# Placing the further expert blocks of a mixture-of-experts layer at even steps over the free block halves

## What was changed

Let X be the number of further pieces and F that of free halves. A free half of rank j (1 to F) now takes further piece k (from 0) if it is the first with j·X > k·F. The comparison is made in products of whole numbers, for each routed row (`s_`) and for each block (`xe`, `vx`). Nothing else changes: the number of pieces, the bytes, the matmuls and the order of the blocks stay.

```diff
-        MS, R, C, nx, fr, Xi, Fi, xst, rq, xe, vx, wf, zero = al(8, 32), al(8, 32), *[al(32) for _ in range(11)]
+        MS, R, C, nx, fr, Xi, Fi, xst, rq, xe, vx, wf, zero, FX = al(8, 32), al(8, 32), *[al(32) for _ in range(12)]
...
             step(e.tensor_tensor(xst, Xi, nx, ALU.subtract))
+            nX, nF = Xi[:, 31:32], zero[:, 0:1]
+            step(e.tensor_scalar(nF, Fi[:, 31:32], 1.0, None, ALU.max))
+            step(e.tensor_scalar(FX, Fi, 1.0, nX, ALU.add, ALU.mult))
...
-            step(e.scalar_tensor_tensor(q_, b_, -2.0, x_, ALU.add, ALU.add))
-            step(e.tensor_tensor(tmp, mid(Fi, 16), bc(q_, 32), ALU.is_le))
+            step(e.scalar_tensor_tensor(q_, b_, -1.0, x_, ALU.add, ALU.add))
+            step(e.tensor_scalar(q_, q_, nF, None, ALU.mult))
+            step(e.tensor_tensor(tmp, mid(FX, 16), bc(q_, 32), ALU.is_le))
...
-            step(e.tensor_scalar(rq, Fi, -1.0, None, ALU.add))
-            step(e.tensor_tensor(cmp, mid(Xi, 32), bc(rq, 32), ALU.is_le))
+            step(e.tensor_scalar(rq, Fi, nX, None, ALU.mult))
+            step(e.tensor_scalar(FX, Xi, nF, None, ALU.mult))
+            step(e.tensor_tensor(cmp, mid(FX, 32), bc(rq, 32), ALU.is_lt))
             step(e.tensor_reduce(xe, cmp, AX, ALU.add))
-            step(e.tensor_scalar(vx, xe, 31.5, None, ALU.is_lt))
+            step(e.tensor_scalar(FX, iota[:, 0:32], nF, None, ALU.mult))
+            step(e.tensor_tensor(cmp, mid(FX, 32), bc(rq, 32), ALU.is_lt))
+            step(e.tensor_reduce(vx, cmp, AX, ALU.add))
+            step(e.scalar_tensor_tensor(vx, vx, nF, rq, ALU.mult, ALU.subtract))
+            step(e.tensor_scalar(vx, vx, nX, None, ALU.is_lt))
             step(e.tensor_tensor(vx, vx, fr, ALU.mult))
```

## What the kernel has to compute

```python
def hier_moe(h, w_rg, b_rg, w_re, b_re, w_gate, w_up, w_down):
    ...
    e_w = jax.nn.softmax(top_v, axis=-1) * g_w[:, None]
    expert_id = g_sel[:, None] * EXPERTS_PER_GROUP + top_i.astype(jnp.int32)
    ...
    def expert_block(args):
        xb, e = args
        hid = jax.nn.silu(xb @ w_gate[e]) * (xb @ w_up[e])
        return hid @ w_down[e]
    ...
    out = jnp.zeros((T, D), jnp.float32).at[tok_pad].add(y.astype(jnp.float32) * w_pad[:, None])
```

## The kernel as it stood

| | |
|---|---|
| time, median of 3 | 4127.98 us (4124.41 to 4129.2) |
| the profiled execution | 4135.84 us, span 4134.0 us |
| PE busy | 3892.2 us (94%) |
| DVE busy | 1749.1 us (42%) |
| POOL busy | 713.3 us (17%) |
| q1, direct loads and stores | 304.55 MB, 19.8% of 16 engines |
| q0, GpSimd's gathers and scatters | 38.85 MB, 2.6% of 16 engines |

### Its profile

The page is one execution under the profiler, slowest core; times in us unless marked ns, Lnnn a source line. Parts: engine busy times, 40 slices in busy tenths (PEclk is TensorE's granted clock), DMA queues, the critical chain, the costliest instruction groups (busy, mean ns, idle before and its releaser), DMA issues.

```text
span 4134.0 us, 44646 instructions
## 1 busy us (share of the span) xinstructions
PE 3892.2 (94%) x16066; PEld 2127.2 (51%) x16066; DVE 1749.1 (42%) x3686; ACT 1388.2 (34%) x3388; POOL 713.3 (17%) x904
## 2 busy tenths in 40 slices
PE   7999899999999999999999999999999999958995
PEld 3444466655444566555465666446655544423331
DVE  2443566355344566354356545113222212343445
ACT  3433555133233555133344444213222312211113
POOL 1021000032012000031144334002222001012331
PEclk9999999999999999999999999999999999979997
DMA  5001210122110331122001010101111010169886
GB/s 203 38 3 38 100 58 21 34 82 72 59 41 21 123 123 46 38 87 82 21 6 39 19 60 33 61 16 42 39 43 38 36 41 31 70 266 356 321 315 227
DMA packets 88168, 346.25 MB, mean 84 GB/s; under 512 B 20984, under 2 KB 52864, under 8 KB 69136
## 3 DMA queue, kind: packets, MB, share of 16 engines
q1 hardware_dynamic: 69520, 304.55, 19.8%
q0 software_dynamic: 18432, 38.85, 2.6%
HBM read 400.91 MB, written 37.83 MB: 106 GB/s over the span
## 4 chain that ended last, share of the span: by engine, by line
PE 86%; DVE 5%; ACT 3%; issue 3%; DMA 2%; POOL 0%; SPq 0%; POOLq 0%; DVEq 0%; ACTq 0%
PE psum L88 40%; PE psum L94 8%; PE psum L1604 6%; PE psum L2058 5%; PE psum L3283 5%; PE psum L942 4%; PE psum L919 4%; PE psum L3305 3%; PE psum L2308 2%; PE psum L2076 1%; DMA arena<-hn_scratch,arena 1%; PE psum L319 1%; PE psum L2265 1%; PE psum L1441 1%; PE psum L1989 1%
## 5 line engine op out<-in xcount | busy, mean ns | idle before, releaser
L88 PE MATMUL psum<-arena 128*128 128x512 f32 (+4 forms) x4576 | 1760.6, 543 | 40.2 <-DVE arena L2830 13.6
L88 PEld LDWEIGHTS psum<-arena 128*128 128x128 f32 (+1 forms) x4576 | 854.2, 189 | 875.6 <-issue 784.0
L94 PE MATMUL psum<-arena 128*128 128x128 f32 (+2 forms) x3024 | 442.3, 281 | 40.2 <-DMA arena<-hn_scratch,arena 10.9
L94 PEld LDWEIGHTS psum<-arena 128*128 128x128 f32 (+2 forms) x3024 | 344.2, 142 | 242.2 <-issue 165.2
L2058 PE MATMUL psum<-arena 128*128 128x512 f32 (+1 forms) x640 | 287.2, 577 | 8.8 <-DVE arena L2109 5.0
L1604 PE MATMUL psum<-arena 128*128 128x512 f32 x576 | 260.1, 600 | 0.9 <-ACT arena L1736 0.9
L3283 PE MATMUL psum<-arena 128*64 x512 | 233.4, 610 | 20.0 <-issue 10.6
L3284 PE MATMUL psum<-arena 128*64 128x512 f32 x512 | 233.4, 611 | 0.0
L175 DVE SCALAR_TENSOR_TENSOR arena<-psum,arena 128x512 f32<-128x512 f32 (+1 forms) x94 | 56.3, 599 | 335.9 <-ACT arena L172 335.9
L942 PE MATMUL psum<-arena 64*128 64x512 f32 (+1 forms) x800 | 167.7, 551 | 21.3 <-ACT arena L1032 13.4
L170 ACT ACTIVATE arena<-psum 128x512 f32<-128x512 f32 (+1 forms) x94 | 49.2, 524 | 409.2 <-PE psum L88 409.2
(11 more groups left out here) (398 smaller groups left out, 4987.3 us busy)
## 6 DMA issues: line engine op xcount, KB each, us to landing
arena<-w_gu SPq DMA_DIRECT2D x32, 2048.0 KB, 8.9
arena<-w_ada SPq DMA_DIRECT2D x24, 2048.0 KB, 7.9
arena<-w_dn SPq DMA_DIRECT2D x32, 1024.0 KB, 7.9
arena<-w_in SPq DMA_DIRECT2D x12, 2048.0 KB, 9.0
arena<-w_out SPq DMA_DIRECT2D x6, 2048.0 KB, 8.1
arena<-gate_rows_scratch SPq DMA_DIRECT2D x36, 256.0 KB, 3.4
x_scratch<-arena SPq DMA_DIRECT2D x18, 512.0 KB, 2.9
arena<-x SPq DMA_DIRECT2D x16, 512.0 KB, 10.8
```

The costliest lines, as they stand in the source:

```text
L88: ins = e.matmul(out, l, r, start=(i == 0), stop=(i == n - 1))
L94: ins = e.transpose(o, i, idn)
```

## Measured

New time over old: 1.0052, so slower.

The changed kernel takes 4150.85 us, median of 5 runs (4146.0 to 4155.34), against 4129.2 us for the kernel before (4124.41 to 4136.4, 5 runs). The ratio is 1.0052, 95% interval 1.0038 to 1.0066: slower by 21.7 us, where 4112 us was forecast.

The account below looks back on a forecast made before the run. The first expert-layer steps were taken as DMA-bound by packed pieces, later ones as TensorE-bound. -28 + 8 + 3 + 2.6 gave -14 to -15 us, called -16 for easier first loads: 4112 us, range 4101 to 4125.

Parts of the forecast that it names:

- the backlog drains before the next one: Expert layer, spread pieces: each adds about 7.5 us of transfer, and a steady step leaves 2.5 to 3 us of bandwidth free.
- The price put on the later pieces: Token-row gathers queued behind six further pieces stall TensorE 0 to 3 us each, 8 us in all with lost clock.
- So about 28 us are lost: First up matmul to step 7's transposes: 116.6 us where 89 would do; packed pieces make DMA the bound, spreading gains 28.
- Alone I estimate 10 to 15 us: Time of a token-row gather queued behind a piece's 2 MB; TensorE wants it about 12 us after its issue.
- The first block's piece stays where it is: 3 us: Start of the expert layer: block 0 keeps its further piece, which takes back 3 us of the gain.
- About 2.6 us: VectorE routing before the first gather: added small operations, comparison and reduction, partly hidden by a wait, cost about 2.6 us.
- The way to slower that was named: Six later pieces each stall their gather 5 us with the clock falling, 30 us in all: 4132 us; slower given 0.06.

## Afterwards

### Why the prediction was wrong

The forecast was 4112 us (4101 to 4125), faster; measured were 4150.85 us against 4129.2, ratio 1.0052 (1.0038 to 1.0066).

**Main cause.** A spread piece arrives too late for its block. (A piece is 64 tokens beyond an expert's first 128, in the lower half of another expert's block; GpSimd gathers its weights again, 2 MB gate and up and 1 MB down.) GpSimd issues the gather of the 2 MB behind the scatter of the results of an earlier block, only 8.5 us before TensorE is ready for it, and beside the direct loads the up stage can start only 12.3 to 14.4 us after that issue. Six of the seven pieces made TensorE wait, 33.0 us in all, and the granted clock fell after five of these waits, so that the six steps lost 47.8 us; packed, the pieces had cost 24.6, and 4.9 more ahead of the first up matmul. Two moves in the order of issue, the piece's 2 MB ahead of the scatter and each gather of token rows one step earlier, with every piece in the same block, brought the cost of the pieces from 48.0 to 6.7 us and the time to 4119.18 us. The first move alone cut the waits in the up stages from 33.0 to 0.5 us and the time to 4129.81. With the weights of no piece moved the kernel takes 4109.64, with the longer routing still in it.

**The step that failed: "the backlog drains before the next one".** The prediction set 7.5 us of transfer for a piece against the bandwidth that four or five steps leave free. That holds over the steps (with both moves the spread pieces fit, and 6.7 us are lost), but it is no statement on when one piece lands. Most of its 2 MB moved soon: GpSimd's queue had some 2 MB through within 8 us of the issue, where the prediction had 7.5 us for the whole 3.1 MB. But TensorE could start only 12.3 to 14.4 us after the issue. The time from issue to need was counted for the token rows only (12 us), not for the piece's own weights: their wait was put at nothing. It could be read from the trace of before: on GpSimd the scatter was issued at 3804.87 us and the gather for block 9 at 3806.20, and TensorE began the up stage of block 9 at about 3814.5: 8.3 us. The two packed pieces that TensorE waited for in the same trace (blocks 3 and 5) were in use 18.4 and 13.5 us after their issue. The price put on the later pieces, 8 us for token rows, was 47.8 us for their own weights.

**"So about 28 us are lost" by packing.** Right in kind and nearly in size: 24.6 us against the kernel without pieces, whose same stretch takes 92.1 us and not 89. What was missed is why seven pieces in a row cost no more. Once TensorE has waited for one, the next has already been issued and gets the length of that wait as additional lead. In the kernel before, the piece of block 3 was waited for (5.55 us), that of block 4 was issued 17 us before its use and cost nothing, block 5's was waited for again (5.1 us), block 6's was not. Two waits in the up stages after the first block, not six. Spread five steps apart, each piece pays in full. This reading is from the trace and was not tried by itself.

**"Alone I estimate 10 to 15 us" for token rows behind a piece.** In the changed kernel this never showed, since the wait for the piece came first. With the piece issued ahead of the scatter they took 15.0 to 18.5 us where the chain shows them, and cost 11.0 us of waiting. So the term was real but named the second transfer in the queue, not the first.

**"The first block's piece stays where it is: 3 us".** Wrong by a misread rule: it moved to block 2, issued 17 us ahead, and cost nothing. The start became 4.9 us shorter from the first gather to the first up matmul, so the term was -4.9 and not +3.

**"About 2.6 us" of routing.** 3.1 measured. Right. With all four terms as measured the sum is -24.6 + 48.0 - 4.9 + 3.1 = 21.6 us: only the later pieces turn its sign.

**The way to slower that was named** (5 us of stall for each of six later pieces, 30 us with the clock, 4132 us) had the right count and nearly the right wait, 5.5 us on average, but put it on the token rows and had the clock inside the 5 us; it comes on top, with 14.8 us for five waits.

**What stays open.** Putting the piece 2.6 us later in the queue cost 71 us (4222.1), not the 15.6 that the lead alone gives, and nine of its thirteen waits were at blocks without a piece. Why the end of a piece comes 4 to 6 us after most of its bytes is argued from the traffic of the queues (the next direct load has the DMA engines by then) and was not tried.

### What to carry to other kernels

Spreading rare, large transfers evens out the bandwidth, but each then has a deadline of its own: read from the trace of before how long ahead of its use each is issued, and compare that with its landing time beside the other traffic (here 8.5 us against 12 to 14), not with its bytes over the peak rate (here about 5 us for 2.1 MB at 420 GB/s, an estimate). If the lead is too short, move the issue first and spread then: spreading alone cost 21.7 us, the order of issue alone brought nothing clear of the noise to the packed kernel (4128.62 us against 4132.42), and both together gained 13 us (4119.18). In a queue look for what stands ahead of a transfer without needing to: here a scatter that waits for the last matmuls of a step held up a gather whose buffer had been free for about 8 us.

### What the runs showed of the hardware that was not expected

- A gather of 2.1 MB in rows of 16 KB was in use 12.3 to 14.4 us after its issue, while the core moved 382 to 419 GB/s in all. GpSimd's queue had moved some 2 MB in the first 8 us; then a direct load came, and 6 us brought 0.30 MB against 2.20, in 160 packets of each queue. By these counts the queues take turns by the packet, and one with small packets gets few bytes beside one with large ones.
- Gathers of weights whose row numbers all lie out of bounds still sent packets: GpSimd's queue has 18432 with seven pieces (38.85 MB) and with none (16.83 MB).
- The highest rate that held was 422 to 426 GB/s over 60 us, at a DMA share of 1.01, with packed pieces and direct loads together. The Trainium skill ("DMA: Bandwidth & Descriptors", "Measured (HBM→SBUF, 128 partitions, SWDGE, issued from GpSimd)") gives 425 for one transfer of 16 MB on a single core, and the trace agrees, with two queues mixed.
- A wait of 5.1 us of TensorE cost 2.8 us more by the clock (7.95 in all), one of 3.8 us only 0.2 more (4.05). In the kernel before a wait of 3.17 us was followed by matmuls at the full rate and one of 2.53 us by three at half of it, so the length of the wait alone does not decide.
- Where the gather of gate and up weights was put two transfers later in the queue, up stages of blocks without a piece waited too, up to 7.19 us, though their gather moves no weights. Why was not tried by itself.
